# Two of the four relayout copies per unit moved from VectorE to ScalarE in a float32 two-block network kernel

## The diff under test

In each of steps 4 to 19 ScalarE makes the copies of s = 0 and 1, VectorE those of s = 2 and 3. The source, the target and the waits of each copy are the same; ScalarE's copies have a semaphore of their own, and stand in its order behind the step's two casts and its copy out of the bank, ahead of the gate's SiLU.

```diff
     def bind(self, sem, segments):
         super().bind(sem, segments)
         ...
+        self.stacked_act = sem("s5_stacked_act")
+
+    def steps_of(self, q, r, s):
+        steps = self.u[32 * r:32 * r + 32, 4 * q:4 * q + 4, :].rearrange("p f (g s) -> p f s g", s=STEP)[:, :, s]
+        return self.stacked[32 * s:32 * s + 32, q, r::4, :], steps
+
+    def act_step(self, act, u):
+        if 4 <= u < 20:
+            q, r = u // 4 - 1, u % 4
+            if u == 4:
+                act.wait_ge(self.operand.low_done, 4)
+            act.wait_ge(self.evacuated, RING + 4 * q + 4)
+            for s in range(2):
+                self.nc.scalar.activation(*self.steps_of(q, r, s), ACT.Copy).then_inc(self.stacked_act, 1)
+        super().act_step(act, u)
 
     def dve_step(self, dve, u):
         ...
             dve.wait_ge(self.evacuated, RING + 4 * q + 4)
-            for s in range(STEP):
-                steps = self.u[32 * r:32 * r + 32, 4 * q:4 * q + 4, :].rearrange("p f (g s) -> p f s g", s=STEP)[:, :, s]
-                self.nc.vector.tensor_copy(self.stacked[32 * s:32 * s + 32, q, r::4, :], steps).then_inc(self.stacked_done, 1)
+            for s in range(2, STEP):
+                self.nc.vector.tensor_copy(*self.steps_of(q, r, s)).then_inc(self.stacked_done, 1)
```

## The program it belongs to

```python
def layer_c(x, norm_g, w_in, lam_re, ..., d, glu_w, glu_b, w_out):
    h = rms_norm(x, norm_g)
    u, gate = jnp.split(h @ w_in, 2, axis=-1)      # 2048 x 4096 weights
    y = s5_ssm(u, lam_re, lam_im, log_step, b_re, b_im, c_re, c_im, d)
    z = jax.nn.gelu(y)
    z = z * jax.nn.sigmoid(z @ glu_w + glu_b)
    return x + (z * jax.nn.silu(gate)) @ w_out
```

## Where the time went without the edit

| | us |
|---|---|
| median of 3 runs | 4107.29 |
| lowest, highest run | 4101.66, 4107.73 |
| profiled execution, its own time | 4102.56 |
| span of the profiled execution | 4100.8 |
| PE busy in the span | 3273.3 (80%) |
| DVE (VectorE) busy | 2407.1 (59%) |
| ACT (ScalarE) busy | 1172.5 (29%) |
| POOL (GpSimd) busy | 945.8 (23%) |

### Profiler output for the unedited kernel

One profiled execution on the slowest core, in us unless ns is written; L12 is line 12 of the kernel. 1 busy time (PEld: TensorE's weight loads), 2 busy tenths in 40 slices (PEclk: granted clock), 3 DMA queues, 4 the chain that ended last, 5 costly groups with the idle time before them and its releaser, 6 DMA issues. The chain is left out here.

```text
span 4100.8 us, 39749 instructions
## 1 busy us (share of the span) xinstructions
PE 3273.3 (80%) x14144; PEld 2268.3 (55%) x14144; DVE 2407.1 (59%) x3241; ACT 1172.5 (29%) x1827; POOL 945.8 (23%) x807
## 2 busy tenths in 40 slices
PE   5899996566999846777777777777998778887598
PEld 1688774445889642333333333335886666776586
DVE  1754324656976567655655655554455456869564
ACT  1432112334533411111111111103454243344543
POOL 0000003001000026554554455530001126300100
PEclk8899997677999978999999999998999578998699
DMA  9675221004965449999999999993553044430053
GB/s 369 254 261 187 80 87 58 6 2 183 386 247 186 136 176 422 427 427 428 427 427 428 427 427 428 427 414 101 186 188 113 4 130 130 156 99 6 27 195 128
DMA packets 177463, 941.90 MB, mean 230 GB/s; under 512 B 22057, under 2 KB 27305, under 8 KB 99017
## 3 DMA queue, kind: packets, MB, share of 16 engines
q0 software_dynamic: 82944, 604.02, 35.4%
q1 hardware_dynamic: 94416, 336.66, 24.1%
HBM read 938.50 MB, written 2.10 MB: 229 GB/s over the span
## 5 line engine op out<-in xcount | busy, mean ns | idle before, releaser
L1459 PE MATMUL bank<-pe_v_rows,pe_diag 128*128 128x512 f32 x1920 | 913.5, 625 | 333.8 <-DMA pe_v_rows<-in_expert_v,pe_staged_v 191.8
L1459 PEld LDWEIGHTS bank<-pe_v_rows,pe_diag 128*128 128x128 f32 x1920 | 365.0, 198 | 881.6 <-issue 575.3
L1322 DVE SCALAR_TENSOR_TENSOR pe_junk<-pe_u_rows,h_rows 128x2048 f32<-128x2048 f32 x256 | 586.9, 2293 | 444.6 <-DMA pe_u_rows<-in_expert_u,pe_staged_u 433.8
L1267 POOL DMA_INDIRECT pe_u_rows<-in_expert_u,pe_staged_u x256 | 342.6, 1338 | 228.7 <-DVE pe_junk L1322 81.3
L1267 POOL DMA_INDIRECT pe_v_rows<-in_expert_v,pe_staged_v x248 | 306.8, 1237 | 340.7 <-PE bank L1459 287.8
L347 DVE TENSOR_TENSOR in_rest<-in_ring,in_top 128x1024 fp32r<-128x1024 f32 x112 | 137.0, 1225 | 283.7 <-ACT in_top L316 283.4
L1420 ACT ACTIVATE pe_diag<-ident,pe_weights 128x128 f32<-128x128 f32 x240 | 92.0, 401 | 734.7 <-PE bank L1459 729.8
L246 PE MATMUL bank<-h_parts,b_top 128*128 128x512 f32 x768 | 268.1, 394 | 9.1 <-DVE b_rest L347 9.0
L347 DVE TENSOR_TENSOR c_rest<-c_ring,c_top 128x1024 fp32r<-128x1024 f32 x128 | 171.7, 1347 | 100.9 <-ACT c_top L316 100.3
L316 ACT ACTIVATE in_top<-in_ring 128x1024 fp32r<-128x1024 f32 x112 | 118.9, 1062 | 386.9 <-PE bank L276 195.3
L347 DVE TENSOR_TENSOR ab_rest<-ab_ring,ab_top 128x1024 fp32r<-128x1024 f32 x112 | 137.2, 1226 | 155.4 <-ACT ab_top L316 155.2
(11 more groups left out here) (513 smaller groups left out, 6488.2 us busy)
## 6 DMA issues: line engine op xcount, KB each, us to landing
b_ring<-in_w_mix SPq DMA_DIRECT2D x128, 512.0 KB, 6.3
in_ring<-in_w_in SPq DMA_DIRECT2D x112, 512.0 KB, 3.8
ab_ring<-in_w_ab SPq DMA_DIRECT2D x112, 512.0 KB, 4.4
mod_ring<-in_w_mod SPq DMA_DIRECT2D x32, 1024.0 KB, 8.1
v_rows<-in_w_mod POOLq DMA_DIRECT2D x32, 1024.0 KB, 7.0
k_cols<-in_w_mod POOLq DMA_DIRECT2D x32, 1024.0 KB, 8.0
c_ring<-in_w_c_in SPq DMA_DIRECT2D x64, 512.0 KB, 4.0
c_ring<-in_w_glu_out SPq DMA_DIRECT2D x64, 512.0 KB, 4.0
```

Source lines behind the costliest of these rows:

```text
L1267: gp.indirect_dma_start(buf[:, slot, :], None, table, bass.IndirectOffsetOnAxis(ap=staged[which][:, tile, e:e + 1], axis=0)).then_inc(sems ...
L1322: nc.vector.scalar_tensor_tensor(out=junk[:, :], in0=ub[:, s, :], scalar=1.0, in1=h2tm[:, tile, :], op0=ALU.mult, op1=ALU.mult, accum_out= ...
L1459: mm = nc.tensor.matmul(banks[4 * tile + b][:, :], diag[:, e % 4, :], vb[:, s, b * 512:(b + 1) * 512], start=False, stop=False, skip_group ...
```

## A guess before measuring

VectorE's slow step beside GpSimd, longer than TensorE's unit, was taken as the bound: of 17.8 us lost, 7 to 10 remain and 8 to 11 are saved. Forecast 4097 us, a saving of 10 us, range 4089 to 4104.

## Timing with the edit

Run time stayed within half a per cent, down by 0.27%.

| | before | with the change |
|---|---|---|
| median of 14 runs, us | 4105.38 | 4095.09 |
| lowest to highest, us | 4101.66 to 4112.97 | 4085.13 to 4102.93 |
| ratio of the times | 1 | 0.9973, 95% interval 0.9965 to 0.9981 |
| span of the profiled execution, us | 4100.8 | 4091.5 |
| input product of the last layer, us | 206.3 | 196.0 |

The kernel became 0.27% faster, about 11 us. The last line of the table is read from the traces, from the start of the first load of the product's weights to the start of the last addition into `c_ug` (3444.4 to 3650.7 before, 3442.2 to 3638.2 after). Nearly the whole gain, 10.3 us, lies there. The spans differ by 9.3 us; the rest is in stretches that the change does not touch (2.2 us less ahead of the product, 3.2 us more behind it).

The account below looks back on a forecast made before the run.

Parts of the forecast that it names:

- copies moved in later steps: From about 3540 us TensorE is busy without a gap and VectorE has time to spare; copies taken there are worth nothing.
- How much could come back: Between 3494 and 3540 us TensorE issues 162 matmuls against 264 at full pace; at most 17.8 us can return.
- 5.57 us a unit: TensorE from about 3540 us, at full clock: a unit of 32 matmuls takes 5.57 us.
- The step and its number: VectorE beside GpSimd: step falls from 10.81 to 7.9 us, and four slow steps fit where three did.
- the waits: TensorE waiting for `c_rest` beside GpSimd: three waits of some 2.3 us, 7 us, stay after the change.
- the clock: TensorE's clock around the remaining waits: a little more time lost, within the 7 to 10 us that remain.
- ScalarE's copy: ScalarE's two moved copies cost about 0.42 us each a step; no wait expected from them.
- The other side: ScalarE's copies delay the next casts; 16 steps of 0.84 us reach TensorE, +13.4 to 4120.7 us; slower given 0.02.

## Afterwards

### Why the prediction was right, and which sizes it missed

**The main cause.** The change made the kernel 0.27% faster (ratio 0.9973, interval 0.9965 to 0.9981), and it did so in a few of the sixteen steps with copies (4 to 19, one step for each unit of 128 output features). While GpSimd prepares the recurrence's tables, VectorE's copies take 1.25 to 1.48 us each in the mean of a step instead of 0.39, and its subtractions, which yield the weights' rest `c_rest` that TensorE needs, 2.0 to 2.5 us instead of 1.23. VectorE's step lasts 10.81 us there against 5.65 us of a unit on TensorE, and TensorE waits. Two copies fewer make the step 7.94 us. Two facts show it: with GpSimd held back until the copies were done, all 64 copies on VectorE took 366 to 396 ns and TensorE had no gap; with two copies on ScalarE only in the later steps 9 to 19, the time did not change (ratio 1.0001, interval 0.9992 to 1.0010).

**Where the gain is.** The prediction put it into the steps beside GpSimd alone, and called the copies moved in later steps worth nothing. That held: with two copies on ScalarE in steps 4 to 9 alone, six of sixteen, the kernel had the whole gain (ratio 0.9974).

**How much could come back.** The prediction took the matmuls that were missing against full pace, 17.8 us. Here are 57 us of the kernel before, and the 57 us of the kernel after that begin at the same point of the stage to within 2 us (columns: stretch, its length, then busy us and count of PE, PEld, DVE, ACT and POOL, granted clock, DMA):
```profile
3483.00:3540.00 57.00, 45.33 (x225) 38.53 (x224) 55.03 (x52) 16.63 (x21) 39.55 (x24) 0.88 0.38 128
```
```profile
3479.00:3536.00 57.00, 52.33 (x285) 44.69 (x284) 53.60 (x44) 32.23 (x45) 42.44 (x24) 0.97 0.46 154
```
At 115 matmuls in 20 us, the pace behind the waits, there would be 328 in each. The kernel before misses 103, or 17.9 us; the kernel after misses 43, or 7.4 us. The 60 in between are 10.4 us, and the product became 10.3 us shorter. The prediction had 7 to 10 us remain and 8 to 11 saved. That the limit was read rightly is shown from the other side too: with all four copies on ScalarE no matmul was missing in those steps, and the product took 185.9 us, 20.4 less than before. That is a little more than 17.9; TensorE ended that execution at a quicker pace, 5.55 us a unit instead of 5.65. The prediction's 5.57 us a unit, taken from the count in 20 us, was 5.65 by the intervals between two units; this makes either loss 0.6 to 0.8 us smaller and leaves their difference nearly as it is.

**The step and its number.** Predicted were 7.9 us a step and four slow steps from 3494 us on where there were three. Measured are four: three of 8.01, 7.94 and 7.93 us, and a last of 6.78, in which GpSimd's work ended.

**A term that was mis-sized: the waits.** Predicted were three waits of about 2.3 us, 7 us, and a little for the clock. There were three, but 4.7 us in all, the longest 2.1; the rest of the 7.4 us was mostly matmuls at a lower granted clock (0.94 in the mean between 3494 and 3523.5). TensorE in the kernel after, the first two waits in brackets and a matmul between them:
```profile
3508.53 0.49 PE L246 MATMUL bank<-h_parts,c_top 128*128 128x512 f32 x1 [2.02 <-DVE c_rest L347]
3510.57 0.63 PE L246 MATMUL bank<-h_parts,c_top 128*128 128x512 f32 x1
3516.46 0.50 PE L246 MATMUL bank<-h_parts,c_top 128*128 128x512 f32 x1 [0.55 <-DVE c_rest L347]
```
Behind the first wait the granted clock fell to the lower of its two levels, 1.2 GHz (0.50 between 3510 and 3512), where such a matmul took 0.63 us instead of 0.40, and the next wait was 0.55 us and not 2.3. That fits VectorE catching up while TensorE runs slower, so that a part of a gap turns into slow matmuls. The waits were priced too high and the clock at almost nothing; that the two errors cancelled and the sum of 7.4 us lay in the range is in part luck.

**A second term that was mis-sized: ScalarE's copy.** It was priced at 0.42 us from the gate's activation on 128x256, which reads its elements one beside the other. The copies read every fourth element, and took 0.666 us, 1.35 us a step and not 0.84. It cost nothing here, because ScalarE had the room: between 3540 and 3560 us it was busy 15.97 of 20 us and TensorE still issued its 115 matmuls, and even four copies a step left TensorE without a wait.

**The other side.** The prediction's way to a slower kernel, in which ScalarE's copies hold up the next casts and cost some 13 us, did not occur; TensorE's waits for `c_rest` fell from 11.7 to 4.7 us.

**Why a short copy suffers so much.** Lines of VectorE and GpSimd in the kernel before (start us, us), first beside GpSimd operations of 512 elements, then of 640:
```profile
3483.58 5.00 DVE L2413 COPY h<-c_ug 32x256 f32<-32x256 f32 x4
3488.61 4.09 DVE L347 TENSOR_TENSOR c_rest<-c_ring,c_top 128x1024 fp32r<-128x1024 f32 x2
...
3498.45 4.94 DVE L347 TENSOR_TENSOR c_rest<-c_ring,c_top 128x1024 fp32r<-128x1024 f32 x2
```
```profile
3488.42 3.20 POOL L2118 TENSOR_TENSOR s_b<-s_raw,s_drive 128x512 f32<-128x512 f32 x2
...
3502.38 3.67 POOL L2118 TENSOR_TENSOR s_b<-s_raw,s_read 128x640 f32<-128x640 f32 x2
```
Beside the 512-element operations a copy took 1.25 us and a subtraction 2.05, which is 0.86 and 0.82 us more than alone (0.39 and 1.23). Beside the 640-element ones four copies took 5.89 us and two subtractions 4.94, which is 1.08 and 1.24 us more for each. The surcharge is about the same for an instruction of 0.39 us and for one of 1.23, and it is larger beside GpSimd's longer operations: in these two kinds it goes with the instruction, not with its length. Not every instruction pays it: VectorE's additions into `c_ug`, which take one input from the matmul's bank, took 411 to 412 ns in the same stretch and 409 to 426 in the whole product. The surcharge fits an engine that waits for an operation of the other each time; the waiting itself has no record of its own in the trace, so this much is inferred.

The Trainium skill, "SBUF — State Buffer", section "Who interferes with whom", says that a VectorE copy in a two-port mode contends with GpSimd for a shared port pair, that a VectorE operation with two inputs in SBUF contends with a GpSimd operation that reads SBUF, and that whichever issues first keeps the pair while the other is blocked entirely; the same section says that ScalarE never waits for another engine. The traces agree that VectorE is slowed and ScalarE is not: VectorE's 0.39 us became 1.47, while ScalarE's ten copies in the kernel with help in steps 4 to 8 alone, all beside GpSimd's work, took 639 to 672 ns, and its 32 copies in the change with GpSimd held back 651 to 682. Which port a copy used, and that one engine was blocked for a whole instruction of the other, no row shows.

### What to carry to other kernels

Look for the stretch in which the waits stand before pricing work that is moved: here ten of sixteen steps were bound by TensorE, and moving copies there changed nothing. Where VectorE's small instructions are several times slower than the same ones elsewhere in the trace (minimum and maximum of one line: 364 and 1671 ns), see what GpSimd does then. The surcharge was as large for a copy of 0.39 us as for a subtraction of 1.23, so taking away short copies, or moving GpSimd's work to a stretch with slack, can give more than their length alone tells. Look for what limits afterwards as well: two copies fewer left a step of 7.94 us, still longer than TensorE's 5.65, and with all four copies on ScalarE the product took 185.9 us instead of 196.0. Moving GpSimd's work has a bound too: held back until the copies were done, it ended behind the product and gave back 4 of 20 us.

### What the runs showed of the hardware that was not expected

At a granted clock of 1.00 and without a gap, TensorE ended the product at one of two paces. The starts of ScalarE's copy out of the bank mark the units; first the kernel before, then the same with GpSimd held back:
```profile
3589.07 0.37 ACT L2560 ACTIVATE c_ug<-bank 128x256 f32<-128x256 f32 x1
3594.72 0.37 ACT L2560 ACTIVATE c_ug<-bank 128x256 f32<-128x256 f32 x1
```
```profile
3589.33 0.36 ACT L2561 ACTIVATE c_ug<-bank 128x256 f32<-128x256 f32 x1
3594.88 0.36 ACT L2561 ACTIVATE c_ug<-bank 128x256 f32<-128x256 f32 x1
```
The intervals are 5.65 and 5.55 us. The slower pace was that of the profiled executions of the kernel before, of the change, of the change with GpSimd held back and of the kernel in which ScalarE helps in steps 9 to 19 alone; the quicker that of the kernel before with GpSimd held back, of those in which ScalarE helps in steps 4 to 8 or 4 to 9 alone, and of the one in which it makes all four copies. The pace can change within an execution: with help in steps 4 to 9 alone the intervals were 5.65 to 5.66 us ahead of the slow steps and 5.54 to 5.55 at the end. Over 31 intervals the two paces differ by 3 us, which is the difference between the two kernels with GpSimd held back. The pace did not follow what was changed, and its cause stays open; lengths of a stage that differ by 3 us in single profiles are not to be explained by the edit alone.

ScalarE took 0.666 us for a 32x256 copy that reads every fourth element, VectorE 0.39 for the same without GpSimd beside it, ScalarE 0.42 for an activation on 128x256 whose elements stand together. The Trainium skill, "SBUF — State Buffer", section "Door 1: The DMA port swizzle (why `[64,N]` ≈ `[32,N]`)", says that each access which crosses to a new 16-byte line of SBUF pays a penalty. A step of four float32 reaches a new line with every element, which would fit ScalarE's 0.666 us, but not VectorE's 0.39; no run here changes the step alone, and the two activations differ in their function and partitions too.
